# GpSimd instead of VectorE makes the low parts of A11 and A12 of the next weight pair in the input projection

## The chip, the core and the metric

The kernel runs on one core of one Trainium2 chip. The metric is the device time of one execution in microseconds (us). The kernel before takes 1175.36 us (median of 3 runs, 1175.01 to 1176.11). One further execution was profiled; its time stands in the table below. Engines are TensorE (PE, with its weight loads as PEld), VectorE (DVE), ScalarE (ACT), GpSimd (POOL) and SyncE (SP, which issues the loads).

## The reference, cut to what matters

One layer of an encoder with two head groups, a short gated convolution and a retention, on 1024 prompt frames, 16 meta tokens and 64 sample frames:

```
hn   = rmsnorm(h, norm_mix_w)
proj = hn @ w_in                       # 1024 x 3584: the input projection
xt, b, c, q, k, v, g = split(proj)
conv_out = b * conv3(c * xt)
q, k = rotary(q), rotary(k); o = retention(q, k, v, state)
ret_out = silu(g) * groupnorm(o)
h = h + [conv_out, ret_out] @ w_out
h = h + relu(rmsnorm(h) @ w_up)^2 @ w_down
```

The change touches the input projection alone. Everything is float32.

## The kernel before

**Products in three passes.** To multiply at float32 accuracy, each operand is split into a high part (rounded to the matmul's format) and a low part (the raw value less its high part). ScalarE makes high parts (`w_high`, L774, the instruction at L783), VectorE low parts (`w_low`, L1322, the instruction at L1332). A product is three matmuls: high by high, high by low, low by high (`passes`, L2063, instructions at L2065 to L2067).

**The input projection.** Columns of `w_in` are worked off in four iterations i (one per head of 128 columns) of three runs r. A run takes a pair of units: r = 0 takes k and q, r = 1 takes g and xt, r = 2 takes c and b. The first 768 tokens are multiplied by Strassen's scheme with seven products; the rest goes directly. The order of TensorE in a run is fixed:

```
BLOCKS = ["D0", "P1", "P2", "D1", "P6", "P5", "P7", "P3", "P4"]
```

D0 and D1 are the direct blocks (24 matmuls each, D0 of the weights A11 and A12, D1 of A21 and A22), each P is a product of 12 matmuls: P1 uses A11, P2 A12, P6 S2, P5 S1, P7 S3, P3 S4, P4 A22. S1 to S4 are sums of the four 128 x 512 weight blocks: S3 = A11 - A21, S1 = A21 + A22, S2 = A22 - S3, S4 = A12 - S2. GpSimd makes them (`weight_sums`, L1977, instructions L1982, L1985, L1988, L1992). Steps of the retention stand between the blocks of r = 1 and r = 2 (`AFTER`, L86): kC, kA, UC, UA and so on.

**Buffers.** The raw weights lie in `i_raw_*`, and the low parts of A21, A22 and the sums are made in place there. The low parts of A11 and A12 can't be: they are written over the high parts of S2 and S4 of the run before:

```
i_lo["A11"] = i_hi["S2"]
i_lo["A12"] = i_hi["S4"]
```

So the low part of the next A11 may be made once P6 has read S2, that of the next A12 once P3 has read S4. In the profile these two appear as `i_hi_S<-i_raw_A,i_hi_A` at L1332, and those of A21 and A22 as `i_lo_A<-i_raw_A,i_hi_A`.

**Who is ordered how.** Every engine works off its own list in order and waits on semaphores. VectorE's list in a run (`run`, L1545) is: low parts of A21 and A22, sum C11, low part of S2, of S1, of S3, of S4, sum C22 (`block_sum`, L1423, at L1434), sum C12 (L1437), with the evictions, the convolution and the retention steps between them. In r = 0 the evictions are rotary embeddings of k and q: three instructions that read a PSUM bank (L1393, L1395, L1396) and one that adds two SBUF tiles (L1397). The low part of the next A11 comes behind that of S4 (in the very first run behind C22), and that of the next A12 behind C12 (in r = 1 ahead of it). GpSimd's list in this stage is nothing but S3, S1, S2, S4 for every run: S3 waits for P7 of the run before (its buffer), S1 for the load of A22 and for C22, S2 for C12, S4 for P3. SyncE loads the next A11 after C11, the next A12 after S4, the next A21 after D1 and the next A22 after P4 (`run`, L646).

**Where TensorE waits.** `direct` (L2208) waits before matmul 1 and matmul 13 for the low part of its weight block, `product` (L2220) for that of its operand. P7 waits for the low part of S3, P3 for that of S4, P4 for C22, kA for the rotated k (k.C12), P1 in r = 1 for the rotated q (q.C21).

Of the kernel before, what the change touches and what calls it, by code (L numbers as in the profile page):

```python
# [29 lines left out]
F32 = mybir.dt.float32  # L30
F32R = mybir.dt.float32r
# [3 lines left out]
P = 128  # L35
# [41 lines left out]
I_RAW = ["A11", "A12", "A21", "A22"]  # L77
I_SUM = ["S3", "S1", "S2", "S4"]
I_HI = ["A11", "A12", "A21", "A22", "S3", "S1", "S2", "S4"]
I_LO = ["A11", "A12", "A21", "A22", "S2", "S1", "S3", "S4"]  # L80
EV_DVE = ["k.D0", "k.C11", "q.D1", "q.C22", "q.C21", "k.C12", "c.D0", "c.C11", "c.C12", "b.C21", "b.C22", "b.D1"]
EV_ACT = ["g.D0", "g.C11", "xt.D1", "xt.C22", "g.C12", "xt.C21"]
PIECES = 3
# [89 lines left out]
def build(nc, x_prompt, x_sample, state_conv, state_ret, meta_tokens, norm_mix_w, w_in, conv_w, ret_gn_w,  # L173
# [3 lines left out]
    with ctx:  # L177
# [9 lines left out]
        def sb(name, shape, at, dt=F32):  # L187
            return nc.alloc_sbuf_tensor_at(name, shape, dt, offset=at)
# [93 lines left out]
        i_low["S1"] = region(2048)  # L282
        i_low["S2"] = region(2048)
        end2 = place["at"]
        i_raw = {name: sb(f"i_raw_{name}", [P, 512], i_low[name]) for name in I_LO}
        i_lo = {name: sb(f"i_lo_{name}", [P, 512], i_low[name], F32R) for name in I_LO if name not in ("A11", "A12")}
        i_lo["A11"] = i_hi["S2"]
        i_lo["A12"] = i_hi["S4"]
        i_taps = {name: i_raw[{"P1": "A11", "P6": "S2", "P5": "S1"}[name]] for name in IN_TAPS}
# [15 lines left out]
        def sem(name):  # L305
            return ctx.enter_context(nc.semaphore(name))
# [26 lines left out]
        iw_sum = sem("iw_sum")  # L333
        iw_hi = sem("iw_hi")
        iw_ready = sem("iw_ready")
        blk_done = sem("blk_done")
        in_tap = sem("in_tap")
        in_sum = sem("in_sum")
# [116 lines left out]
        def blk(i, r, name):  # L455

            return i * (RUNS * NB) + (r + 1) * NB + BLOCKS.index(name) + 1
# [847 lines left out]
        def _(dve):  # L1305
# [16 lines left out]
            def w_low(i, r, name):  # L1322

                dve.wait_ge(iw_hi, n_part(I_HI, i, r, name))
                uses = {"A21": "S1", "A22": "S2", "S3": "S2", "S2": "S4"}
                if name in uses:
                    dve.wait_ge(iw_sum, n_part(I_SUM, i, r, uses[name]))
                if name == "A11":
                    dve.wait_ge(blk_done, blk(i, r - 1, "P6"))
                elif name == "A12":  # L1330
                    dve.wait_ge(blk_done, blk(i, r - 1, "P3"))
                dve.tensor_tensor(i_lo[name][:, :], i_raw[name][:, :], i_hi[name][:, :].bitcast(F32), ALU.subtract).then_inc(iw_ready, 1)  # L1332

            def w_low_next(i, r, name):
                if r + 1 < RUNS:
                    w_low(i, r + 1, name)
                else:
                    w_low(i + 1, 0, name)

            def tx_low(name, count):  # L1340
                dve.wait_ge(tx_hi_ready, count)
# [72 lines left out]
            for t in range(4, XTILES):  # L1414
                lo_parts(t)
                if t + 1 < XTILES:
                    normed(t + 1)
            w_low(0, 0, "A11")
            w_low(0, 0, "A12")
            tx_low("T1", 1)  # L1420
            dve.wait_ge(rope_in, 32)

# [122 lines left out]
            def run(i, r, first, last):  # L1545
                more = not (last and r + 1 == RUNS)

                def steps(place):
                    for name in AFTER.get((r, place), []):
                        if name in BY_DVE:  # L1550
                            take_step(i, name)

                w_low(i, r, "A21")
                w_low(i, r, "A22")
                if r == 2:
                    evict(i, "c", "D0")
                steps("D0")
                steps("P1")
                if first and r == 0:
                    evict(i, "k", "D0")  # L1560
                    tx_low("T2", 2)
                block_sum(i, r, "C11")
                w_low(i, r, "S2")
                if r == 0 and not first:
                    evict(i, "k", "D0")
                elif r == 2:
                    evict(i, "c", "C11")
                steps("P2")
                w_low(i, r, "S1")
                if first and r == 0:  # L1570
                    tx_low("T3", 3)
                    w_low(i, r, "S3")
                    tx_low("T4", 4)
                    w_low(i, r, "S4")
                    evict(i, "k", "C11")
                elif r == 0:
                    evict(i, "k", "C11")
                    w_low(i, r, "S3")
                    w_low(i, r, "S4")
                else:  # L1580
                    steps("D1")
                    w_low(i, r, "S3")
                    w_low(i, r, "S4")
                if r == 0:
                    evict(i, "q", "D1")
                if more and not (first and r == 0):
                    w_low_next(i, r, "A11")
                steps("P6")
                steps("P5")
                if last and r == 2:  # L1590
                    split_out(0)
                    split_out(1)
                block_sum(i, r, "C22")
                if first and r == 0:
                    w_low_next(i, r, "A11")
                if r == 0:
                    evict(i, "q", "C22")
                steps("P7")
                if last and r == 2:
                    mid_low(0)  # L1600
                elif r == 2:
                    conv(i, 0)
                if r != 1:
                    block_sum(i, r, "C12")
                if more:
                    w_low_next(i, r, "A12")
                if r == 1:
                    block_sum(i, r, "C12")
                if r == 0:
                    evict(i, "q", "C21")  # L1610
                    evict(i, "k", "C12")
                if r == 2:
                    evict(i, "c", "C12")
                    steps("P3")
                    if last:
                        conv(i, 0)
                    evict(i, "b", "C21")
                    if last:
                        split_out(2)
                        split_out(3)  # L1620
                        mid_low(1)
                        split_out(4)
                        split_out(5)
                        mid_low(2)
                    conv(i, 1)
                    evict(i, "b", "C22")
                    conv(i, 2)
                    evict(i, "b", "D1")
# [312 lines left out]
        def _(pool):  # L1941
# [33 lines left out]
                pool.tensor_tensor(buf[3], buf[3], buf[1], ALU.subtract).then_inc(hpart_sum, 1)  # L1975

            def weight_sums(i, r):  # L1977
                w = {name: i_raw[name][:, :] for name in I_LO}
                pool.wait_ge(iw_in["A11"], 16 * (i * RUNS + r + 1))
                pool.wait_ge(iw_in["A21"], 16 * (i * RUNS + r + 1))  # L1980
                pool.wait_ge(blk_done, blk(i, r - 1, "P7"))
                pool.tensor_tensor(w["S3"], w["A11"], w["A21"], ALU.subtract).then_inc(iw_sum, 1)  # L1982
                pool.wait_ge(iw_in["A22"], 16 * (i * RUNS + r + 1))
                pool.wait_ge(in_sum, summed(i, r - 1, "C22"))
                pool.tensor_tensor(w["S1"], w["A21"], w["A22"], ALU.add).then_inc(iw_sum, 1)  # L1985
                pool.wait_ge(in_sum, summed(i, r - 1, "C12"))
                pool.wait_ge(iw_sum, n_part(I_SUM, i, r, "S3"))
                pool.tensor_tensor(w["S2"], w["A22"], w["S3"], ALU.subtract).then_inc(iw_sum, 1)  # L1988
                pool.wait_ge(blk_done, blk(i, r - 1, "P3"))
                pool.wait_ge(iw_sum, n_part(I_SUM, i, r, "S2"))  # L1990
                pool.wait_ge(iw_in["A12"], 16 * (i * RUNS + r + 1))
                pool.tensor_tensor(w["S4"], w["A12"], w["S2"], ALU.subtract).then_inc(iw_sum, 1)  # L1992

            def group(g):
                d = {name: do_raw[:, D_OF[name], :] for name in D_OF}
# [45 lines left out]
            for n in range(PIECES):  # L2041
                token_parts(n)
            pool.wait_ge(hpart_out, 64 * PIECES)
            with pool.Fori(0, HEADS) as i:
                for r in range(RUNS):
                    weight_sums(i, r)
            for n in range(PAIRS):
                pair_parts(n)
            pool.wait_ge(ht_ready, TILES)
# [12 lines left out]
        def _(pe):  # L2062
# [145 lines left out]
            def direct(i, r, name):  # L2208
                un = 2 * r + (name == "D1")
                out = ps[IN_BANK[name]][:, 0:width(un)]  # L2210
                for kk in range(KT):
                    part = f"A{un % 2 + 1}{kk // 4 + 1}"
                    if kk % 4 == 0:
                        pe.wait_ge(iw_ready, n_part(I_LO, i, r, part))
                    k = kk % 4 * P
                    last = passes(out, i_hi[part][:, k:k + P], i_lo[part][:, k:k + P], hn_hi[:, kk, DIRECT:DIRECT + width(un)],
                                  hn_lo[:, kk, DIRECT:DIRECT + width(un)], start=kk == 0, stop=kk == KT - 1)
                last.then_inc(blk_done, 1)

            def product(i, r, name):  # L2220
                part, tokens = UP_OPERANDS[name]
                pe.wait_ge(iw_ready, n_part(I_LO, i, r, part))
                if name == "P1":
                    pe.wait_ge(v_taken, XTILES)
                elif name == "P6":
# [294 lines left out]
```

## Time and profile before

| what | value |
| --- | --- |
| median of 3 runs | 1175.36 us (1175.01 to 1176.11) |
| the profiled execution's own time | 1177.58 us |
| its span, first to last instruction | 1175.8 us |
| busy, PE / PEld / DVE / ACT / POOL | 1161.0 / 1061.5 / 931.1 / 548.0 / 379.9 us |
| granted TensorE clock | full in all 40 slices of the span |

The input projection is the stretch from about 68 us to 374 us of the span. Busy time is what an engine executed; a wait of an engine matters only where TensorE ends up waiting for it. The profile names for each idle stretch the instruction that ended it, and the views used below are the page's engine list, the table of waits, the instructions of one tile, and the timeline.

### The profile page before, as it was taken

Reading aid. Unit: us, or ns where it says so; the run is one execution under the profiler, and the core shown is the slowest. Engines: PE = TensorE matmul, PEld = TensorE weight load, DVE = VectorE, ACT = ScalarE, POOL = GpSimd, SP = SyncE. Lnnn points to the kernel's source line nnn. Section 1 sums busy time; section 2 is a strip of 40 time slices with the busy share of each in tenths; the row PEclk is TensorE's granted clock in tenths of the full one; section 3 lists DMA queues with packets and bytes.
Section 4 is the critical chain, followed back from the end, with each engine's and each line's share of the span. In section 5 each row is a group of like instructions: output and inputs, shape, how many; then the busy total and the mean of one; then the engine's idle time right before and its main releaser. Section 6 shows DMA issues by size and latency. Waiting matters only on the chain.

```text
span 1175.8 us, 20816 instructions
## 1 busy us (share of the span) xinstructions
PE 1161.0 (99%) x6346; PEld 1061.5 (90%) x6346; DVE 931.1 (79%) x1630; ACT 548.0 (47%) x1140; POOL 379.9 (32%) x282
## 2 busy tenths in 40 slices
PE   8999999999999999999999999999999999999998
PEld 6899999999999888979989989988998998998996
DVE  6467796887968754499898898898889889889877
ACT  7544434343254432546435435434534633643556
POOL 3401131112220045344343343343433333334303
PEclk9999999999999999999999999999999999999999
DMA  7631111211121441431021021021012112102204
GB/s 268 185 112 37 41 50 36 65 43 40 49 68 62 144 152 36 152 99 45 28 71 54 18 71 54 27 62 62 27 54 62 40 40 71 54 18 71 62 27 153
DMA packets 99714, 82.66 MB, mean 70 GB/s; under 512 B 9936, under 2 KB 82640, under 8 KB 99680
## 3 DMA queue, kind: packets, MB, share of 16 engines
q1 hardware_dynamic: 99392, 81.47, 22.3%
q10 hardware_dynamic: 288, 0.79, 0.2%
q8 instruction: 16, 0.26, 0.1%
q14 instruction: 18, 0.15, 0.0%
HBM read 70.95 MB, written 11.28 MB: 70 GB/s over the span
## 4 chain that ended last, share of the span: by engine, by line
PE 87%; DVE 6%; DMA 3%; issue 1%; ACT 1%; POOL 1%; SPq 1%; POOLq 0%; DVEq 0%; ACTq 0%
PE pp L2065 27%; PE pp L2067 27%; PE pp L2066 27%; PE pp L2071 1%; PE pp L2072 1%; DMA out<-ncs 1%; DVE wo_lo L1536 1%; PE pp L2085 1%; DMA h<-in_x_prompt 1%; DVE mid_lo L1543 1%; PE pp L2199 1%; PE pp L2188 1%; PE pp L2181 1%; PE pp L2198 1%; DMA xr<-in_x_prompt 0%
## 5 line engine op out<-in xcount | busy, mean ns | idle before, releaser
L1752 DVE TENSOR_TENSOR h<-pp,h 128x512 f32<-128x512 f32 x420 | 267.5, 680 | 6.0 <-PE pp L2067 5.9
L2065 PE MATMUL pp<-do_hi,fo_hi 128*128 128x512 f32 x452 | 177.0, 392 | 2.0 <-DVE fo_lo L1745 2.0
L2067 PE MATMUL pp<-do_hi,fo_lo 128*128 128x512 f32 x452 | 176.4, 390 | 0.0
L2066 PE MATMUL pp<-do_lo,fo_hi 128*128 128x512 f32 x452 | 176.4, 390 | 0.0
L2065 PE MATMUL pp<-mid_hi,fo_hi 128*128 128x384 f32 (+1 forms) x528 | 170.0, 322 | 0.0
L2067 PE MATMUL pp<-mid_hi,fo_lo 128*128 128x384 f32 (+1 forms) x528 | 170.0, 322 | 0.0
L2066 PE MATMUL pp<-mid_lo,fo_hi 128*128 128x384 f32 (+1 forms) x528 | 169.9, 322 | 0.0
L1059 ACT ACTIVATE fo_hi<-fo_flat 128x512 fp32r<-128x512 f32 x124 | 75.7, 625 | 115.9 <-POOL fo_flat L2025 60.9
L1701 DVE TENSOR_TENSOR fo_lo<-fo_flat,fo_hi 128x512 fp32r<-128x512 f32 x124 | 103.2, 854 | 6.3 <-ACT fo_hi L1059 6.3
L2065 PEld LDWEIGHTS pp<-do_hi,fo_hi 128*128 128x128 f32 x452 | 84.8, 188 | 22.8 <-DVE fo_lo L1745 3.1
L2067 PEld LDWEIGHTS pp<-do_hi,fo_lo 128*128 128x128 f32 x452 | 84.9, 188 | 18.1
L2066 PEld LDWEIGHTS pp<-do_lo,fo_hi 128*128 128x128 f32 x452 | 84.9, 188 | 17.0
L2065 PEld LDWEIGHTS pp<-mid_hi,fo_hi 128*128 128x128 f32 x528 | 99.1, 188 | 0.7
L2066 PEld LDWEIGHTS pp<-mid_lo,fo_hi 128*128 128x128 f32 x528 | 99.1, 188 | 0.6
L2067 PEld LDWEIGHTS pp<-mid_hi,fo_lo 128*128 128x128 f32 x528 | 99.1, 188 | 0.0
L2065 PE MATMUL pp<-hn_hi,i_hi_A 128*128 128x320 f32 (+3 forms) x288 | 94.5, 328 | 0.1
L1745 DVE TENSOR_TENSOR fo_lo<-fo_flat,fo_hi 128x512 fp32r<-128x512 f32 x109 | 78.9, 725 | 18.5 <-PE pp L2067 15.6
L2066 PE MATMUL pp<-hn_lo,i_hi_A 128*128 128x320 f32 (+3 forms) x288 | 92.1, 320 | 0.0
L1728 DVE TENSOR_TENSOR do_lo<-do_raw,do_hi 128x512 fp32r<-128x512 f32 x109 | 80.9, 769 | 13.8 <-POOL do_raw L2009 7.2
L1092 ACT ACTIVATE fo_hi<-fo_flat 128x512 fp32r<-128x512 f32 x109 | 63.4, 621 | 16.3 <-POOL fo_flat L2013 15.7
L1982 POOL TENSOR_TENSOR i_raw_S<-i_raw_A,i_raw_A 128x512 f32<-128x512 f32 x12 | 15.5, 1288 | 165.9 <-PE pp L2067 160.1
L783 ACT ACTIVATE i_hi_A<-i_raw_A 128x512 fp32r<-128x512 f32 x48 | 30.0, 631 | 81.2 <-DMA i_raw_A<-in_w_in 80.4
(293 smaller groups left out, 2775.5 us busy)
## 6 DMA issues: line engine op xcount, KB each, us to landing
fo_flat<-in_w_up SPq DMA_DIRECT2D x64, 256.0 KB, 2.9
do_raw<-in_w_down SPq DMA_DIRECT2D x49, 256.0 KB, 3.3
i_raw_A<-in_w_in SPq DMA_DIRECT2D x48, 256.0 KB, 3.1
xr<-in_x_prompt SPq DMA_DIRECT2D x8, 512.0 KB, 6.4
do_hraw<-in_w_down SPq DMA_DIRECT2D x15, 256.0 KB, 2.5
tx_raw_T<-tx_parts SPq DMA_DIRECT2D x3, 768.0 KB, 5.9
xt_parts<-fo_hraw SPq DMA_DIRECT2D x9, 256.0 KB, 2.9
xt_raw<-xt_parts SPq DMA_DIRECT2D x3, 768.0 KB, 8.5
```

The lines of the kernel that those rows point to most:

```text
L783: act.activation(i_hi[name][:, :], i_raw[name][:, :], ACT.Copy).then_inc(iw_hi, 1)
L1059: act.activation(fo_hi[:, at, :], fo_raw[:, at, :], ACT.Copy).then_inc(ww_hi, 1)
L1092: act.activation(fo_hi[:, A_AT[name], :], fo_raw[:, A_AT[name], :], ACT.Copy).then_inc(f_hi_ready, 1)
L1536: dve.tensor_tensor(wo_lo[sl], raw[m % 4], wo_hi[sl].bitcast(F32), ALU.subtract).then_inc(wo_ready, 1)
L1701: dve.tensor_tensor(fo_lo[:, at, :], fo_raw[:, at, :], fo_hi[:, at, :].bitcast(F32), ALU.subtract).then_inc(ww_ready, 1)
L1728: dve.tensor_tensor(do_lo[:, i, :], do_raw[:, i, :], do_hi[:, i, :].bitcast(F32), ALU.subtract).then_inc(d_ready, 1)
L1745: dve.tensor_tensor(fo_lo[:, at, :], fo_raw[:, i, :], fo_hi[:, i, :].bitcast(F32), ALU.subtract).then_inc(f_ready, 1)
L1752: dve.tensor_tensor(h_part(p, q), bank_of(p, q)[:, :], h_part(p, q), ALU.add).then_inc(dve_add, 1)
L1982: pool.tensor_tensor(w["S3"], w["A11"], w["A21"], ALU.subtract).then_inc(iw_sum, 1)
L2065: pe.matmul(out, a_hi, b_hi, start=start, stop=False, skip_group_check=again)
L2066: pe.matmul(out, a_hi, b_lo, start=False, stop=False, skip_group_check=again)
L2067: return pe.matmul(out, a_lo, b_hi, start=False, stop=stop, skip_group_check=again)
```

## The change

VectorE no longer makes the low parts of A11 and A12, neither ahead of the first run nor for the next run inside a run. GpSimd makes them: the first two ahead of its loop, the others behind S4 of each run but the last, the next A11 after P6 and the next A12 after P3. A semaphore of their own, `iw_early`, tells TensorE of them; D0 waits for it, P1 and P2 (which follow D0 and use the same blocks) no longer wait. VectorE's list loses the two instructions, so C12 directly follows what stood ahead of it. GpSimd's loop over four iterations becomes one over three and a written-out last one, whose last run has no next pair.

```diff
-I_LO = ["A11", "A12", "A21", "A22", "S2", "S1", "S3", "S4"]
+I_EARLY = ["A11", "A12"]
+I_LO = ["A21", "A22", "S2", "S1", "S3", "S4"]
...
+        iw_early = sem("iw_early")
...
@@ VectorE, w_low @@
-                if name == "A11":
-                    dve.wait_ge(blk_done, blk(i, r - 1, "P6"))
-                elif name == "A12":
-                    dve.wait_ge(blk_done, blk(i, r - 1, "P3"))
                 dve.tensor_tensor(i_lo[name][:, :], i_raw[name][:, :], i_hi[name][:, :].bitcast(F32), ALU.subtract).then_inc(iw_ready, 1)
...
@@ VectorE, ahead of the runs @@
-            w_low(0, 0, "A11")
-            w_low(0, 0, "A12")
             tx_low("T1", 1)
...
@@ VectorE, run @@
-                if more and not (first and r == 0):
-                    w_low_next(i, r, "A11")
                 steps("P6")
...
                 block_sum(i, r, "C22")
-                if first and r == 0:
-                    w_low_next(i, r, "A11")
...
-                if r != 1:
-                    block_sum(i, r, "C12")
-                if more:
-                    w_low_next(i, r, "A12")
-                if r == 1:
-                    block_sum(i, r, "C12")
+                block_sum(i, r, "C12")
...
@@ GpSimd @@
+            def w_low(i, r, name):
+                pool.wait_ge(iw_hi, n_part(I_HI, i, r, name))
+                pool.wait_ge(blk_done, blk(i, r - 1, "P6" if name == "A11" else "P3"))
+                pool.tensor_tensor(i_lo[name][:, :], i_raw[name][:, :], i_hi[name][:, :].bitcast(F32), ALU.subtract).then_inc(iw_early, 1)
+
+            def pair_sums(i, r, last):
+                weight_sums(i, r)
+                if not (last and r + 1 == RUNS):
+                    for name in I_EARLY:
+                        if r + 1 < RUNS:
+                            w_low(i, r + 1, name)
+                        else:
+                            w_low(i + 1, 0, name)
...
-            with pool.Fori(0, HEADS) as i:
+            w_low(0, 0, "A11")
+            w_low(0, 0, "A12")
+            with pool.Fori(0, HEADS - 1) as i:
                 for r in range(RUNS):
-                    weight_sums(i, r)
+                    pair_sums(i, r, False)
+            for r in range(RUNS):
+                pair_sums(HEADS - 1, r, True)
...
@@ TensorE, direct @@
                     if kk % 4 == 0:
-                        pe.wait_ge(iw_ready, n_part(I_LO, i, r, part))
+                        if part in I_EARLY:
+                            pe.wait_ge(iw_early, n_part(I_EARLY, i, r, part))
+                        else:
+                            pe.wait_ge(iw_ready, n_part(I_LO, i, r, part))
...
@@ TensorE, product @@
-                pe.wait_ge(iw_ready, n_part(I_LO, i, r, part))
+                if part in I_LO:
+                    pe.wait_ge(iw_ready, n_part(I_LO, i, r, part))
```

## Rows read from the trace of the kernel before

**Rows 1.** The page, busy time of each engine: us (share of the span) and instructions

```profile
PE 1161.0 (99%) x6346; PEld 1061.5 (90%) x6346; DVE 931.1 (79%) x1630; ACT 548.0 (47%) x1140; POOL 379.9 (32%) x282
```

**Rows 2.** Table of waits of TensorE's weight loads, 50 to 376 us: total, times, longest

```profile
PEld pp L2170 <- DVE kT L1397: 0.8, 1, 0.8
PEld pp L2065 <- DVE i_lo_A L1332: 0.7, 2, 0.4
PEld pp L2065 <- DVE pp L1434: 0.5, 1, 0.5
PEld pp L2065 <- DVE qT L1397: 0.3, 1, 0.3
```

**Rows 3.** Instructions on tile i_raw_A: count, ns min/median/max, first and last start; loads

```profile
L1332 DVE TENSOR_TENSOR i_hi_S<-i_raw_A,i_hi_A x24: 674/682/693, 57.3 to 347.0; 128x512 fp32r<-128x512 f32 x24
L1332 DVE TENSOR_TENSOR i_lo_A<-i_raw_A,i_hi_A x24: 677/1764/1782, 67.0 to 353.5; 128x512 fp32r<-128x512 f32 x24
L1982 POOL TENSOR_TENSOR i_raw_S<-i_raw_A,i_raw_A x12: 1270/1293/1301, 50.7 to 341.2; 128x512 f32<-128x512 f32 x12
...
L1988 POOL TENSOR_TENSOR i_raw_S<-i_raw_A,i_raw_S x12: 1297/1394/2277, 53.2 to 351.7; 128x512 f32<-128x512 f32 x12
...
DMA to landing us min/median/max: 2.8/3.1/9.8
```

**Rows 4.** Timeline of POOL and DVE, end of run i=1, r=0: start us, length us

```profile
171.21 1.30 POOL L1985 TENSOR_TENSOR i_raw_S<-i_raw_A,i_raw_A 128x512 f32<-128x512 f32 x1 [6.09 <-DMA i_raw_A<-in_w_in]
172.46 1.61 POOL L1988 TENSOR_TENSOR i_raw_S<-i_raw_A,i_raw_S 128x512 f32<-128x512 f32 x1
174.14 1.62 POOL L1992 TENSOR_TENSOR i_raw_S<-i_raw_A,i_raw_S 128x512 f32<-128x512 f32 x1
...
171.32 0.55 DVE L1396 TENSOR_TENSOR rot<-pp,sin_t 64x384 f32<-64x384 f32 x1
171.90 1.02 DVE L1397 TENSOR_TENSOR kT<-kT,rot 128x384 f32<-128x384 f32 x1
172.85 3.47 DVE L1332 TENSOR_TENSOR i_lo_A<-i_raw_A,i_hi_A 128x512 fp32r<-128x512 f32 x2
```

**Rows 5.** Timeline of run i=1, r=0 around the end of P6 and the start of P7

```profile
158.02 1.37 ACT L783 ACTIVATE i_hi_A<-i_raw_A 128x512 fp32r<-128x512 f32 x2 [3.42 <-DMA i_raw_A<-in_w_in]
...
159.21 0.34 PE L2067 MATMUL pp<-tx_hi_T,i_lo_S 128*128 128x384 f32 x1
...
159.59 0.56 DVE L1397 TENSOR_TENSOR kT<-kT,rot 128x384 f32<-128x384 f32 x1
160.07 1.28 DVE L1332 TENSOR_TENSOR i_lo_S<-i_raw_S,i_hi_S 128x512 fp32r<-128x512 f32 x2
...
161.49 0.34 PE L2065 MATMUL pp<-tx_hi_T,i_hi_S 128*128 128x384 f32 x1
```

**Rows 6.** Timeline of the very first run, i=0, r=0, and the start of the second

```profile
81.14 1.75 DVE L1342 TENSOR_TENSOR tx_lo_T<-tx_raw_T,tx_hi_T 128x1536 fp32r<-128x1536 f32 x1
...
86.61 1.29 POOL L1982 TENSOR_TENSOR i_raw_S<-i_raw_A,i_raw_A 128x512 f32<-128x512 f32 x1 [29.80 <-PE pp L2067]
...
87.13 1.12 DVE L1397 TENSOR_TENSOR qT<-qT,rot 128x320 f32<-128x320 f32 x1
88.18 0.55 DVE L1434 TENSOR_TENSOR pp<-pp,i_raw_S 128x384 f32<-128x384 f32 x1
...
88.78 0.44 PE L2065 MATMUL pp<-tx_hi_T,i_hi_A 128*128 128x384 f32 x1 [0.16 <-DVE pp L1434]
...
97.66 0.66 PE L2170 MATMUL pp<-ident,kT 128*128 128x128 f32 x4 [0.43 <-DVE kT L1397]
```

**Rows 7.** Timeline: run i=1, r=1 behind the lows; end of P4 of i=1, r=2

```profile
186.46 0.69 DVE L1501 TENSOR_TENSOR sm<-pp,hc 128x512 f32<-128x512 f32 x1 [1.88 <-PE pp L2188]
...
221.43 0.33 PE L2067 MATMUL pp<-tx_hi_T,i_lo_A 128*128 128x384 f32 x1
...
221.90 0.54 DVE L1460 TENSOR_TENSOR mid<-pp,mid 128x384 f32 x1
```

More of the change, by code:

```diff
@@ L284, in build @@
         end2 = place["at"]
-        i_raw = {name: sb(f"i_raw_{name}", [P, 512], i_low[name]) for name in I_LO}
-        i_lo = {name: sb(f"i_lo_{name}", [P, 512], i_low[name], F32R) for name in I_LO if name not in ("A11", "A12")}
+        i_raw = {name: sb(f"i_raw_{name}", [P, 512], i_low[name]) for name in I_EARLY + I_LO}
+        i_lo = {name: sb(f"i_lo_{name}", [P, 512], i_low[name], F32R) for name in I_LO}
         i_lo["A11"] = i_hi["S2"]
@@ L1327, in w_low @@
                     dve.wait_ge(iw_sum, n_part(I_SUM, i, r, uses[name]))
-                if name == "A11":
-                    dve.wait_ge(blk_done, blk(i, r - 1, "P6"))
-                elif name == "A12":
-                    dve.wait_ge(blk_done, blk(i, r - 1, "P3"))
                 dve.tensor_tensor(i_lo[name][:, :], i_raw[name][:, :], i_hi[name][:, :].bitcast(F32), ALU.subtract).then_inc(iw_ready, 1)
[L1334 to L1338, printed above, removed]
             def tx_low(name, count):
@@ L1977, in weight_sums @@
             def weight_sums(i, r):
-                w = {name: i_raw[name][:, :] for name in I_LO}
+                w = {name: i_raw[name][:, :] for name in I_EARLY + I_LO}
                 pool.wait_ge(iw_in["A11"], 16 * (i * RUNS + r + 1))
```

## The prediction

> **What bounds the kernel now.** Read the engine list first: TensorE is busy 1161.0 us of the span of 1175.8, VectorE 931.1 [rows 1]. The kernel is bound by TensorE nearly everywhere, so an instruction taken off VectorE is worth only the TensorE waits that it caused. Next the table of waits of TensorE's weight loads over the input projection (a weight load stands ahead of each matmul, so it shows a stall first): all that VectorE makes TensorE wait there is 0.8 + 0.7 + 0.5 + 0.3 = 2.3 us [rows 2]. That caps the gain. It is 0.2% of 1175.36, which is about what a measurement of this kernel can tell from no change.
>
> Then the tile view, for durations. The 24 low parts that move take VectorE 682 ns each, at most 693. The equal ones of A21 and A22 take 1764 ns in the median [rows 3]. Those run beside GpSimd's sums, and that difference decides this case.
>
> The timeline says how the two engines get in each other's way. L1396, which reads a PSUM bank, keeps its 0.55 us beside GpSimd's 171.21 to 172.51. L1397, which reads two SBUF tiles, starts at 171.90 and is through only some 0.4 us after that sum's end. The two lows after it take 3.47 us instead of 2 x 0.68 = 1.36, while GpSimd's sums stretch to 1.61 and 1.62 us [rows 4]. So a VectorE instruction with two SBUF inputs and a GpSimd sum take turns: one that comes while the other runs is held to its end, then does its work. Each turn of GpSimd in a row of such VectorE instructions costs VectorE about 1.2 us.
>
> **The change, part by part.**
>
> *Removed from VectorE:* 24 instructions of 0.68 us, two for each of the twelve runs; 16 us of busy time. Nearly none lies on TensorE's path:
> - In the transitions r = 2 to r = 0, the convolution and the evictions behind the removed low of A12 look like a full queue, but their first link, the eviction of b.C21, waits for P4. P4's last pass ends at 221.76 and the eviction starts at 221.90 [rows 7]. What VectorE saves ahead of it becomes idle time. So the two D1 stalls (0.7 us in rows 2) stay.
> - In r = 1, VectorE waits for TensorE behind the lows anyway (1.88 us ahead of sm [rows 7]).
> - In r = 0 to r = 1, the chain up to the rotated k ends in L1397, which is held by GpSimd's S1 (started by the landing of A22) whether it comes at 171.3 or 171.9 [rows 4].
> - Only in the very first run does VectorE trail TensorE all the way: P4 late by the 0.5 us in rows 2, P1 of the second run by 0.3, kA by 0.8.
>
> *Added to GpSimd:* the same 24 subtractions. No row shows GpSimd writing this format. The nearest rows are its sums of the same shape, 1293 ns in the median, 1270 the least, 2277 the greatest [rows 3]. I take 1.3 us and keep 1.27 and 2.28 as ends.
>
> The same rows give 682 ns on VectorE and 1293 on GpSimd, 0.61 us more for each. The Trainium skill, GPSIMD Engine Reference, section 4.1 Engine selection, speaks against the move: it wants elementwise work on a tile on VectorE and calls GpSimd about twice as slow for two inputs. By that alone the change would cost 24 x 0.61 = 15 us; this holds only if TensorE waited for each of them, and the rows of the next two points show that it does not.
>
> *The deadlines of the moved parts.* A12's low may start after P3 and is wanted by the second half of D0. Between lie P4 and twelve matmuls of D0. A product lasts about 2.1 us (from P6's last pass at 159.21 to P7's first at 161.49 is P5 and one pass [rows 5]), so nearly 4 us for 1.3 us of work; even 2.28 fits. A11's low starts after P6, three products earlier still. Ahead of the first run GpSimd starts them when ScalarE's high parts are there, about when VectorE did (57.3 [rows 3]), and its sums follow some 5 us later, still ahead of D0. Cost: nothing.
>
> *GpSimd's list.* S3 of the next run now stands behind A12's low: from after P7 to after P3, plus 1.3. S3 is then ready some 2.6 us behind P3. S1 after it waits for A22, which SyncE loads after P4: 2.1 + 3.1 us landing [rows 3] = 5.2 us behind P3. So S1, and with it S2, S4, VectorE's lows of A21 and A22 and the loads that hang on S4, keep their times. No DMA moves. The written-out last iteration and the new semaphore lie in GpSimd's idle time (380 of 1176 us busy [rows 1]); cost nothing while that cover holds.
>
> *The new collisions.* These are what the change puts on the path. Take r = 0 of i = 1 [rows 5]. P6's last pass ends at 159.55, A11's high part is there (ScalarE is through at 159.39), so GpSimd's low comes at about 159.6. VectorE has just begun L1397 (159.59) and then has the lows of S3 and S4 (160.07, 1.28 us for both). In turns: GpSimd runs from 160.07 to 161.36, S3's low ends at 161.36 + 0.56 = 161.92. P7 wants it and stands at 161.49 now. It starts at about 161.95: 0.46 us late. (If GpSimd goes first, 0.55; if VectorE keeps the port for all three, 0.) S4's low comes at 162.5, ahead of P3; A11's low of 0.68 is gone from ahead of C22, which ends about 0.5 late with more than that to spare before P4. The same order stands in i = 2 and 3: 3 x 0.46 = +1.4 us.
>
> In the first run, P6 ends while VectorE is within the low part of T4 (81.14 to 82.89). GpSimd takes the next turn to 84.2, S4's low is 1.2 us later, the rotation of q.D1 no longer meets S3's sum (L1397 1.12 us at 87.13 becomes 0.5), C22 starts at 88.8 instead of 88.18. P4 moves from 88.78 to about 89.4 [rows 6]: +0.6. After that VectorE has gained the two lows, 1.2 us, and rotated q and k are in time for P1 and kA: the stalls of 0.3 and 0.8 [rows 2] go; I count 1.0 of their 1.1, since kA was left with little to spare. Sum of this place: 0.6 - 1.0 = -0.4 us. Bounds: -1.0 (P4 not later) to +0.6 (nothing given back).
>
> In r = 1 the meeting of A11's low with S4's low holds VectorE for at most 1.3 us, which the 1.88 us of waiting takes up. In r = 2 VectorE is through with its lows by then; S3's sum no longer meets the first convolution, which gains nothing for TensorE, as said.
>
> **Sum:** -0.4 + 1.4 = +1.0 us on the profiled execution, 1177.58 to 1178.6 (span 1175.8 to 1176.8). That execution lies 2.2 us above the median of the runs; carried to the median, 1175.36 + 1.0 = **1176.4 us**. This is no change that a measurement can tell.
>
> **The rivals.**
>
> *GpSimd's turn comes after VectorE's row.* If VectorE's back-to-back lows keep the port, P7 is not late, and only the first run's effect is left: -0.4, at best -1.0: 1175.0 (1174.3 to 1175.4). For it: L1397 starts just ahead of GpSimd's low [rows 5]. Against it: in the two lows of 3.47 us, GpSimd got a turn between them [rows 4]. Chance 0.2.
>
> *GpSimd's low part is slow.* It writes the rounded format, which none of its instructions here does. At 2.28 us, 1 us more than taken, P7 is 1.46 late three times and P4 in the first run 1.6, with 1.0 given back: 4.4 + 0.6 = +5.0: 1180.4, slower. It decides from about 1.64 us: 0.34 more at four places brings +1.0 to +2.4. Against it: VectorE writes the rounded format as fast as the plain one, 682 ns [rows 3] beside L1397's ordinary pace of 0.56 for 384 columns [rows 5]. Chance 0.12.
>
> *The whole cap is gained.* All four kinds of waits in rows 2 go: -2.3, 1173.1. This needs the D1 stalls to hang on VectorE's count of instructions, against the eviction that starts 0.14 us behind P4 [rows 7]. Chance 0.05. Even this is at the edge of what counts as faster.
>
> **How the numbers follow.** The forecast has the remaining 0.63. It, the first rival and half of the third lie within 0.2% (1173.0 to 1177.7), as does a little of the second: same 0.85. Slower 0.11, the larger part of the second rival. Faster 0.04. The range runs from the first rival's best end, 1174.3, to 1178.8: three times 0.55 and +0.6 give +2.25, 1177.6, and a low part of 1.8 us adds some more. Outside lie the third rival and the slow half of the second, and some of the scatter of the runs.
>
> **What would show it.** In the profile after: 24 GpSimd instructions of `i_hi_S<-i_raw_A,i_hi_A` near 1.3 us; P7 of r = 0 in i = 1 to 3 waiting 0.4 to 0.5 us for VectorE's low of S3; those lows and L1397 ahead of them lengthened; the waits for L1397 (kA, P1) gone; P4 of the first run later by 0.6 us; the two D1 stalls still there; S1 still started by a load. The prediction is wrong if the GpSimd lows take over 1.6 us, if the table of waits shows none for S3's low, if D0 waits for GpSimd, or if the stretch from the first D0 to the end of the projection changes by over 2 us either way.

## The result, and the profile after

Over 21 runs of each, the changed kernel takes 1177.76 us in the median (1175.44 to 1179.72), the kernel before 1175.44 (1174.19 to 1177.07): a ratio of 1.0016, 95% interval 1.0009 to 1.0022. That is 2.3 us by the medians, inside the 0.2% that the forecast called no change, and on the side that it named. The interval leaves out 1, so it is a small loss all the same, clear of the scatter of these runs. The profiled execution took 1179.35 us, 1.8 more than the one of before.

The engine list of the page, as in [rows 1], and the tile view of the raw weights, as in [rows 3]:

```profile
PE 1161.3 (99%) x6346; PEld 1061.5 (90%) x6346; DVE 924.4 (79%) x1606; ACT 548.0 (47%) x1140; POOL 412.5 (35%) x306
```

```profile
L1978 POOL TENSOR_TENSOR i_hi_S<-i_raw_A,i_hi_A x24: 1271/1290/1783, 57.3 to 346.4; 128x512 fp32r<-128x512 f32 x24
L1963 POOL TENSOR_TENSOR i_raw_S<-i_raw_A,i_raw_A x12: 1277/1296/1611, 59.8 to 347.7; 128x512 f32<-128x512 f32 x12
```

The 24 low parts are on GpSimd now (L1978), at 1290 ns in the median: as long as its sums. VectorE lost 24 instructions of 0.68 us, 16.4 us, but its busy time fell only by 931.1 - 924.4 = 6.7. Added up one by one, its remaining instructions became 7.7 us longer; the other 2.0 us are no loss, since the records of neighbours overlap by some 0.08 us, and a removed instruction takes that much less out of the busy time. The groups that grew most are the low parts of the S tiles (3.3 us), the twelve small TENSOR_SCALARs of the last section (3.2), the rotation of q (2.3) and the low parts of A21 and A22 (1.2); the convolution lost 1.7. The low parts of the S tiles took VectorE 687 ns at most before, and after:

```profile
L1330 DVE TENSOR_TENSOR i_lo_S<-i_raw_S,i_hi_S x48: 675/683/1790, 77.2 to 364.2; 128x512 fp32r<-128x512 f32 x48
```

The table of waits of the weight loads over the same stretch as [rows 2], and below it that of the matmuls themselves (a weight load that is in time can stand ahead of a matmul that is not):

```profile
PEld pp L2064 <- issue: 2.1, 3, 0.8
PEld pp L2064 <- DVE pp L1424: 1.0, 1, 1.0
PEld pp L2204 <- DVE mid L1520: 0.7, 1, 0.7
PEld pp L2064 <- DVE i_lo_A L1330: 0.6, 2, 0.4
```

```profile
PE pp L2064 <- DVE i_lo_S L1330: 0.7, 2, 0.4
PE pp L2064 <- DVE pp L1424: 0.6, 1, 0.6
PE pp L2064 <- ACT i_raw_S L878: 0.5, 1, 0.5
PE pp L2204 <- DVE mid L1520: 0.3, 1, 0.3
```

The waits for L1397 (L1389 here), rotated k and q, are gone. The wait of P4 in the first run (`pp L1434`, now L1424) has grown from 0.5 to 1.0. New is `i_lo_S`, the low part of S3 that P7 wants. The third late P7, that of i = 2, is the row that names ScalarE; its releaser is inferred. The row "issue" of the weight loads, three times with 2.1 us in all, is these same three late P7: the weight loads sit idle for 0.65 to 0.82 us ahead of them.

The timeline at P7 of i = 1, r = 0, against [rows 5]:

```profile
159.19 1.60 POOL L1978 TENSOR_TENSOR i_hi_S<-i_raw_A,i_hi_A 128x512 fp32r<-128x512 f32 x1 [6.57 <-ACT i_hi_A L785]
...
159.07 0.56 DVE L1389 TENSOR_TENSOR kT<-kT,rot 128x384 f32<-128x384 f32 x1
159.55 2.39 DVE L1330 TENSOR_TENSOR i_lo_S<-i_raw_S,i_hi_S 128x512 fp32r<-128x512 f32 x2
...
161.57 0.41 PE L2064 MATMUL pp<-tx_hi_T,i_hi_S 128*128 128x384 f32 x1 [0.36 <-DVE i_lo_S L1330]
```

L1389 keeps its 0.56 us, GpSimd is held (1.60 for 1.29), then the two lows of VectorE take 2.39 us where they took 1.28. That is the collision foreseen. The first of the two, S3's, alone, and below it the same place of i = 2:

```profile
159.55 1.79 DVE L1330 TENSOR_TENSOR i_lo_S<-i_raw_S,i_hi_S 128x512 fp32r<-128x512 f32 x1
...
235.55 1.30 POOL L1978 TENSOR_TENSOR i_hi_S<-i_raw_A,i_hi_A 128x512 fp32r<-128x512 f32 x1 [5.82 <-ACT i_hi_A L785]
...
235.58 1.68 DVE L1389 TENSOR_TENSOR kT<-kT,rot 128x384 f32<-128x384 f32 x1
```

S3's low ends at 161.33, and P7 starts 0.24 us later. At i = 2 GpSimd starts just ahead of L1389, keeps its 1.30, and it is L1389 that is held, to 1.68; S3's low comes after it.

The first run, against [rows 6]:

```profile
82.30 1.63 POOL L1978 TENSOR_TENSOR i_hi_S<-i_raw_A,i_hi_A 128x512 fp32r<-128x512 f32 x1 [17.29 <-PE pp L2066]
...
82.69 1.79 DVE L1330 TENSOR_TENSOR i_lo_S<-i_raw_S,i_hi_S 128x512 fp32r<-128x512 f32 x1
...
88.53 0.56 DVE L1424 TENSOR_TENSOR pp<-pp,i_raw_S 128x384 f32<-128x384 f32 x1
...
89.14 0.44 PE L2064 MATMUL pp<-tx_hi_T,i_hi_A 128*128 128x384 f32 x1 [0.63 <-DVE pp L1424]
...
97.08 0.60 PE L2169 MATMUL pp<-ident,kT 128*128 128x128 f32 x4
```

S4's low takes 1.79 us beside GpSimd's A11 low; the rotation of q no longer meets S3's sum; C22 ends 0.35 later, P4 comes late (0.36 by these times, 0.48 counted from the first D0, which starts 0.12 earlier here). After that kA (L2169) starts without a wait.

To add this up, the start of each block of TensorE was taken from the trace, relative to the first D0, and set against the first profile of before. The table gives by how much the delay grows at a block (us; minus: it shrinks; what grows or shrinks elsewhere is in the last column alone). P7 is that of r = 0 in i = 1, 2, 3; "D1 (3,2)" is the second direct product of i = 3, r = 2; "P2 (0,1)" stands for kA, the step before it.

| profile | P4 (0,0) | P1 (0,1) | P2 (0,1) | P7, i = 1 / 2 / 3 | D1 (3,2) | end of projection |
|---|---|---|---|---|---|---|
| changed kernel | +0.48 | -0.32 | -0.68 | +0.52 / +0.69 / +0.52 | +0.55 | +1.89 |
| e5, before again | 0 | 0 | 0 | 0 / 0 / 0 | +0.51 | +0.51 |
| e6, changed again | +0.48 | -0.32 | -0.68 | +0.59 / +0.69 / +0.52 | 0 | +1.13 |
| e12, changed, longer list | +0.47 | -0.33 | -0.68 | +0.59 / +0.50 / +0.51 | 0 | +1.41 |
| e1, A12 alone | -0.32 | -0.06 | 0 | 0 / 0 / 0 | +0.49 | -0.33 |
| e2, A11 alone | +0.48 | -0.33 | 0 | +0.61 / +0.51 / +0.53 | +0.17 | +2.24 |
| e3, A11 behind P7 | 0 | -0.33 | +0.12 | 0 / 0 / 0 | +0.49 | +0.06 |
| e4, idle subtraction | +0.48 | 0 | 0 | +0.61 / +0.52 / +0.51 | +0.52 | +3.03 |
| e7, A12 alone again | -0.32 | -0.05 | 0 | 0 / 0 / 0 | +0.27 | -0.53 |
| e8, S3 before A12 | 0 | -0.32 | +0.10 | 0 / 0 / 0 | 0 | +0.03 |
| e9, S3, A11, A12 | 0 | -0.32 | -0.68 | 0 / 0 / 0 | 0 | +1.59 |
| e10, early in first run only | +0.47 | -0.32 | -0.07 | 0 / 0 / 0 | +0.19 | +0.22 |
| e11, e7 with longer list | -0.32 | -0.05 | 0 | 0 / 0 / 0 | 0 | -0.77 |

One step was not foreseen: D1 (3,2), +0.55. There the transpose tA (L2204) waits for VectorE behind the lows of A21 and A22, which wait for GpSimd's S1, which waits for the landing of A22.

### The profile page after: what moved, and what is told of

It is laid out like the page before. It is cut to its first block, busy times and chain, and to the rows that moved or that the text cites. A ratio compares the mean times of both kernels' runs of the same rounds, so it can differ in the third digit from the quotient of the medians.

```text
span 1177.4 us, 20769 instructions
## 1 busy us (share of the span) xinstructions
PE 1161.3 (99%) x6346; PEld 1061.5 (90%) x6346; DVE 924.4 (79%) x1606; ACT 548.0 (47%) x1140; POOL 412.5 (35%) x306
## 4 chain that ended last, share of the span: by engine, by line
PE 85%; DVE 6%; DMA 3%; issue 2%; POOL 1%; ACT 1%; SPq 1%; DVEq 0%; POOLq 0%; ACTq 0%
PE pp L2064 26%; PE pp L2066 26%; PE pp L2065 26%; PE pp L2070 1%; PE pp L2071 1%; DMA out<-ncs 1%; PE pp L2084 1%; DMA h<-in_x_prompt 1%; PE pp L2198 1%; PE pp L2187 1%; PE pp L2197 1%; DVE wo_lo L1526 1%; PE pp L2180 1%; DVE mid L1460 1%; DVE i_lo_S L1330 0%
## 5 line engine op out<-in xcount | busy, mean ns | idle before, releaser
L1978 POOL TENSOR_TENSOR i_hi_S<-i_raw_A,i_hi_A 128x512 fp32r<-128x512 f32 x24 | 33.4, 1394 | 179.4 <-PE pp L2066 154.3
```

The lines of the kernel that those rows point to most:

```text
L1978: pool.tensor_tensor(i_lo[name][:, :], i_raw[name][:, :], i_hi[name][:, :].bitcast(F32), ALU.subtract).then_inc(iw_early, 1)
```

## The experiments

Each ratio below is to runs of the kernel before that were taken beside the experiment, whose medians differ: 1177.20 us for e1 to e4, 1176.63 for e5 to e8, 1177.56 for e9 to e12.

The theory: the loss is GpSimd's A11 low, started behind P6, taking a turn ahead of VectorE's S3 low; the gain is in the first run alone. Rivals: the loss comes from GpSimd making the parts at all (a later signal, the longer list), or from A12's low; or the step at D1 (3,2) belongs to the change.

### The parts alone: e1 and e2

e1 leaves A11's low with VectorE, e2 A12's:

```diff
-I_EARLY = ["A11", "A12"]
+I_EARLY = ["A12"]        # e1
+I_EARLY = ["A11"]        # e2
```

> GpSimd makes the low part of A12 alone, VectorE that of A11 as before. Theory (the loss is GpSimd's low of A11 taking a turn ahead of VectorE's low of S3): P7 of r = 0 isn't late in i = 1 to 3, and in the first run S3's sum, now behind P3, no longer meets the rotation of q.D1, so P4 (0.4 us), P1 (0.3) and kA (0.7) are on time: about -1.4 us against before, 1174.0. Rival (the loss comes from GpSimd's list: S3 and the sums behind it later, or the written-out last iteration): both are here too, so +0.5 to +2 against before and no shorter P4 wait.

> GpSimd makes the low part of A11 alone, VectorE that of A12 as before. Theory: P7 of r = 0 is 0.5 us late in each of i = 1 to 3, P4 of the first run 0.5 late, and of the first run's gain only part comes back since VectorE keeps A12's low: +1.6 to +2.0 us against before. Rival (GpSimd's list): A12's low does not stand ahead of S3 here, so no loss or only a small one, 0 to +0.5.

Measured: e1 1178.37 us, ratio 1.0011 (1.0002 to 1.0020); e2 1179.42, ratio 1.0019 (1.0010 to 1.0028). In the blocks e2 has all three late P7 and the late P4, e1 none of them. So the loss belongs to A11, as the theory says. Two expectations failed. e1's gain at P1 and kA did not come (0.06 us of 1.0); its GpSimd makes S3's sum behind A12's low, and there the sum meets the rotation of q of C22, which the same kernel's timeline shows:

```profile
90.04 1.29 POOL L1976 TENSOR_TENSOR i_raw_S<-i_raw_A,i_raw_A 128x512 f32<-128x512 f32 x1
...
90.42 1.32 DVE L1397 TENSOR_TENSOR qT<-qT,rot 128x384 f32<-128x384 f32 x1
```

And e1's time is above before although its projection ends 0.33 earlier; that loss lies behind the projection (below).

### The place of A11's low, and the collision without the change: e3 and e4

```diff
-  pool.wait_ge(blk_done, blk(i, r - 1, "P6" if name == "A11" else "P3"))
+  pool.wait_ge(blk_done, blk(i, r - 1, "P7" if name == "A11" else "P3"))   # e3, on the changed kernel
```

```diff
+  def no_use(i):                                             # e4, on the kernel before
+      pool.wait_ge(iw_hi, n_part(I_HI, i, 1, "A11"))
+      pool.wait_ge(blk_done, blk(i, 0, "P6"))
+      pool.tensor_tensor(u[:, 0:512], hn_hi[:, 0, 0:512].bitcast(F32), hn_hi[:, 1, 0:512].bitcast(F32), ALU.subtract)
...
   weight_sums(i, r)
+  if r == 0:
+      no_use(i)
```

> As the changed kernel, but GpSimd's low of A11 waits for P7 in place of P6. Theory: it no longer meets VectorE's lows of S3 and S4, P7 of r = 0 is on time in i = 1 to 3; in the first run it takes the place of S3's sum beside the rotation of q.D1, so P4 is late as before, and P1 and kA come on time: about -1.0 us against before, 1174.4, and 2 to 3 us under the changed kernel. Rival (GpSimd's list): the list is even later, so no better than the changed kernel, +2.

> The kernel before, with one GpSimd subtraction of no use (128x512, two SBUF tiles that don't change in this stage, a result that nothing reads) behind P6 in r = 0 of each i; all low parts stay with VectorE. Theory: the collision alone costs the time: P7 0.5 us late in i = 1 to 3, P4 of the first run 0.5 to 0.6 late and nothing given back: about +2 us against before. Rival (only the dependence on GpSimd's result costs): nothing waits for it, so 0.

Measured: e3 1176.85 us, ratio 0.9995 (0.9986 to 1.0004); e4 1180.52, ratio 1.0028 (1.0018 to 1.0038). The timeline of e3 at the same place, then that of e4:

```profile
163.70 1.30 POOL L1978 TENSOR_TENSOR i_hi_S<-i_raw_A,i_hi_A 128x512 fp32r<-128x512 f32 x1 [10.12 <-PE pp L2066]
...
159.92 1.29 DVE L1330 TENSOR_TENSOR i_lo_S<-i_raw_S,i_hi_S 128x512 fp32r<-128x512 f32 x2
```

```profile
161.05 1.69 POOL L1997 TENSOR_TENSOR u<-hn_hi 128x512 f32<-128x512 f32 x1 [5.89 <-PE pp L2074]
...
161.50 2.39 DVE L1332 TENSOR_TENSOR i_lo_S<-i_raw_S,i_hi_S 128x512 fp32r<-128x512 f32 x2
```

With A11's low behind P7, VectorE's lows take 1.29 us again and no P7 is late, though GpSimd still makes all 24 parts from a written-out list. With the kernel before and a subtraction that nothing waits for, they take 2.39 us and every late P7 is there, with the same late P4. So the collision alone makes these delays; the dependence on GpSimd and its longer list do not.

### Both kernels again: e5 and e6

> The kernel before once more, for a second profile of it. In question is the step of +0.5 us at the second direct product (D1) of i = 3, r = 2, which stands in the profile after and in four of the experiments beside the first profile of before: there the load of A22 into the run before it landed 3.3 us after its issue, in the others 3.6 to 3.9. If that step is chance in the landing (my theory), this profile can show it too: A22 issued to its sum over 3.5 us and D1 of (3,2) about 0.5 us late beside the first profile, no other block of the projection moved by over 0.15 us. If the step is the change's doing, this profile repeats the 3.3 us and no block moves. Time: equal to before, ratio 1.000 within 0.001.

> The changed kernel once more, for a second profile and on the chip of the other three. Theory (GpSimd's A11 low part takes a turn ahead of VectorE's S3 low part): P4 of the first run +0.5, P1 and kA of the second together -1.0, P7 of r = 0 in i = 1 to 3 +0.5 to +0.7 each, as in its first profile; a step at D1 of (3,2) only if the load of A22 lands late. Chance in the profiles would show as other places or sizes. Time 1.0 to 2.3 us above before.

Measured: e5 1176.73 us, ratio 1.0003 (0.9994 to 1.0012); e6 1178.30, ratio 1.0014 (1.0005 to 1.0023). The step at D1 (3,2) is in the second profile of before, +0.51, and not in the second one of the changed kernel. In e5 A22's load, S1 behind it and the late transpose read:

```profile
347.19 0.37 SPq L584 DMA_DIRECT2D i_raw_A<-in_w_in  x1
...
351.10 1.30 POOL L1985 TENSOR_TENSOR i_raw_S<-i_raw_A,i_raw_A 128x512 f32<-128x512 f32 x1 [8.58 <-DMA i_raw_A<-in_w_in]
...
356.67 0.66 PE L2205 MATMUL pp<-ident,on 128*128 128x128 f32 x4 [0.29 <-DVE mid L1530]
```

From issue to S1 it is 3.91 us here, 3.27 in the first profile of before (issued at 347.18, S1 at 350.45), 3.94 in the first of the changed kernel, 3.10 in e6. The step goes with the landing and not with the change. The fourteen profiles bear it out: where S1 starts 3.01 to 3.29 us after the issue there is no step, at 3.57 (e2, e10) it is 0.17 and 0.19, at 3.66 (e7) 0.27, and at 3.88 to 3.94 it is 0.49 to 0.55. What is left at the end of the projection in the three profiles of the changed order is 1.89 - 0.55 = 1.34, 1.13 and 1.41 us.

### GpSimd's order: e8, e9 and e10

e8 gives GpSimd A12's low alone and puts the next run's S3 ahead of it; e9 does so with both lows; e10 is the changed kernel with P6 kept for A11's low ahead of the second run of i = 0 only, P7 elsewhere. The edits are shortened here.

```diff
   weight_sums(i, r)            # without S3
-  w_low(next, "A11"), w_low(next, "A12")
+  first_sum(next)              # S3: e8, e9
+  w_low(next, "A11")           # e9 alone
+  w_low(next, "A12")
...
-  blk(i, r - 1, "P6" if name == "A11" else "P3")
+  blk(i, r - 1, ("P6" if i == 0 and r == 1 else "P7") if name == "A11" else "P3")   # e10
```

> As e7, and GpSimd makes the next run's sum S3 ahead of A12's low part, not behind it. In e1 the sum, pushed behind A12's low part, met the rotation of q in C22's place (L1397, 1.32 us), and so ate what VectorE had saved. Theory of turns: here the sum meets q of D1 as in before, so P4 of the first run stays where it was (within 0.15 us), q of C22 takes 0.56 us, and kA comes 0.6 to 0.8 us earlier; no late P7; end of the projection -0.7 us. Time 0.7 us below before, if the FFN keeps its time. If order among GpSimd's instructions doesn't matter, the projection ends as in e7.

> As the changed kernel, but GpSimd's order for the next run is the sum S3, then A11's low part, then A12's, so none of them starts before P7. Theory of turns: no P7 late (as in e3), P4 of the first run where it was in before (as in e8, within 0.15 us), P1 of the second run -0.3, kA -0.2 to -0.7 more, D1 of (2,0) -0.2 to -0.3; end of the projection -0.7 to -1.3 beside before where A22's load of (3,1) lands as early, 0.5 more where it doesn't. If the loss came from GpSimd making the parts at all and not from where its turns fall, P7 stays late by 0.5 at three places. Time 0.5 to 1.3 us below before.

> As the changed kernel, but A11's low part waits for P7 everywhere save ahead of the second run of i = 0, where it waits for P6 as in the change. Theory: the first run as in the changed kernel (P4 +0.5, P1 -0.3, kA -0.7), D1 of (2,0) -0.3, no late P7 of r = 0 in i = 1 to 3; end of the projection -0.8 beside before (+0.5 where A22's load of (3,1) lands late). This separates the gain of the first run from e3, which lost kA's share by moving A11's low part there too. Time 0.4 to 1.3 us below before.

Measured: e8 1178.81 us, ratio 1.0017 (1.0008 to 1.0026); e9 1178.50, ratio 1.0009 (1.0000 to 1.0018); e10 1176.71, ratio 0.9992 (0.9983 to 1.0002). The times of e8 and e9 missed: both were expected below before and lie above it, e8 for what it loses behind the projection (next section). P4 and P7 went as the theory of turns says in all three. kA did so only in e9. The timelines show why: first e10, where kA is late, then e6, where it isn't.

```profile
96.08 1.29 POOL L1969 TENSOR_TENSOR i_raw_S<-i_raw_A,i_raw_S 128x512 f32<-128x512 f32 x1
...
96.11 1.68 DVE L1389 TENSOR_TENSOR kT<-kT,rot 128x384 f32<-128x384 f32 x1
```

```profile
95.93 1.71 POOL L1969 TENSOR_TENSOR i_raw_S<-i_raw_A,i_raw_S 128x512 f32<-128x512 f32 x1
95.94 0.56 DVE L1389 TENSOR_TENSOR kT<-kT,rot 128x384 f32<-128x384 f32 x1
```

The last link to kA, L1389, meets GpSimd's S2. Where it starts 0.11 (e12) or 0.07 us ahead (first profile of the changed kernel) to 0.01 behind (e6) it takes 0.56 us and GpSimd is held; where it starts 0.03 behind (e10) it is held, 1.68. The gain of 0.68 us at kA hangs on a few hundredths of a microsecond, and of the three profiles of the changed order one has it by 0.11 us, one by 0.07 and one with nothing to spare.

e9 also showed a cost that no reasoning had: D1 of r = 0 in i = 1 to 3 comes 0.72 (0.85 with its second half), 0.98 and 0.77 us late. The table of waits of e9's weight loads, then its timeline ahead of i = 2:

```profile
PEld pp L2067 <- DVE i_lo_A L1330: 3.4, 3, 1.4
```

```profile
218.33 3.16 POOL L1981 TENSOR_TENSOR i_hi_S<-i_raw_A,i_hi_A 128x512 fp32r<-128x512 f32 x2
...
218.83 1.52 DVE L1460 SCALAR_TENSOR_TENSOR mid<-u,cw,mid 128x384 f32 x1
...
229.86 1.29 DVE L1330 TENSOR_TENSOR i_lo_A<-i_raw_A,i_hi_A 128x512 fp32r<-128x512 f32 x2 [0.17 <-issue]
```

GpSimd's lows now hold the convolution (L1460, 1.52 us where 0.62 is its pace), later links meet S1 and S2 in another order, and the lows of A21 and A22 start at 229.86 instead of 228.64. So S3 first is not the better order. e10 has the lowest median beside before, but its interval takes in 1; no version that is shown to beat both was found.

### The loss of A12 alone behind the projection: e7, e11 and e12

e7 is e1 without the second wait for A11's low ahead of P1. e11 is e7, and e12 the changed kernel, with three small matmuls more at the start, which come out as six instructions (6352 on PE for 6346):

```diff
-  if part not in I_EARLY:
+  if part in I_LO and part != "A11":        # e7, on e1
       pe.wait_ge(iw_ready, n_part(I_LO, i, r, part))
...
   keep_warm(3)
+  for _ in range(3):                        # e11, e12
+      keep_warm(1)
   transposed_x(0)
```

> As e1 (GpSimd makes A12's low part alone), but TensorE's list has no second wait for A11's low part ahead of P1, so it is as long as in the changed kernel. In the projection as e1: P4 of the first run -0.3, no late P7, end of the projection -0.3 or better. e1 lost 2 us after that, over the FFN loop in steps of 0.1 us. If that hung on the length of TensorE's list, the FFN steps go here and the time is 0.3 to 1.4 us below before; if it hung on A12's move or on the chip, they stay and the time is again about 1 us above before.

> As e7 (A12's low part alone on GpSimd), with three small matmuls more among those that keep TensorE busy while it waits for the first input: TensorE's list is three instructions longer ahead of every loop, with the start of D0 within 0.5 us of where it was. e1, e7 and e8 all lost 1.6 to 2.0 us over the FFN loop, at the jump back of each turn, and 0.9 after the last store, with no operand late. If this hangs on where the loop lies in TensorE's memory, the steps change here (gone, or of another size). If it hangs on A12's move, they stay as in e7: f0 to the last FFN matmul +1.7 beside before, the tail +0.9, and the time again 1.5 us above before.

> The changed kernel with the same three small matmuls. Projection as in the change (+1.1 to +1.9). If where the loop lies in TensorE's memory sets the time of the jump back, the FFN loop, which took the same in the changed kernel as in before within 0.2 us, may be 1.5 to 2 us longer or shorter here; if not, it takes the same again, and the time is 1.7 to 2.3 us above before.

Measured: e7 1178.19 us, ratio 1.0013 (1.0004 to 1.0022); e11 1178.03, ratio 1.0004 (0.9995 to 1.0013); e12 1178.43, ratio 1.0005 (0.9996 to 1.0015). e7 told nothing of the wait: the lists of e1 and e7 came out equally long, so it is e1 once more. From the first matmul of the FFN's down projection to the last, e1, e8, e7 and e11 take 2.00, 1.64, 1.66 and 2.01 us more than the first profile of before, and 0.91 to 0.93 more from there to the end; the changed kernel takes -0.02, 0.21 and 0.45 more (first profile, e6, e12), and 0.05 at the end. The kernel before itself took 0.23 more in its second profile (e5), so that is scatter. The waits of the weight loads between 540 and 1170 us, of e11 and then of before:

```profile
PEld pp L2076 <- issue: 4.8, 18, 0.5
```

```profile
PEld pp L2065 <- issue: 2.6, 14, 0.2
```

No operand is late there; TensorE waits for its own instructions: in before 14 times, once a turn of the loop (42.7 us) at its jump back, 0.17 to 0.20 us each; in e11 0.27 to 0.31 each in most turns, and at four places more. Six instructions more on its list changed nothing in either kernel, so that it is where the loop lies on TensorE's list is not borne out. What in the A12-only kernels lengthens the jump stays open. For the question here it is enough that the changed kernel doesn't have it. Between the projection and the down projection the profiles differ as well, from 1.95 us less than the first profile of before (e11) to 3.44 more (e9), the changed kernel by -0.24, -0.75 and -0.18 and e5 by -0.36. What sets this stays open; it is as large as anything measured here, so the argument rests on the blocks of the projection and not on the span of one profile.

## Why the prediction was right

**What bounds it, and the cap.** Right: VectorE's 16 us were worth next to nothing, TensorE's busy time is unchanged, and what moved are single waits of under 0.7 us.

**The new collisions at P7.** Foreseen as 3 x 0.46 = +1.4; measured 1.73 us in the first profile after, 1.80 in e6, 1.60 in e12. The place, the instruction and the order (S3's low behind GpSimd's turn) were right, and e3 and e4 show the cause. The size was 0.04 to 0.23 short at each. The turns came as the step had them: S3's low ended 2.2 to 2.4 us behind P6's last pass at all nine places of these three profiles, where the step had 2.37 (159.55 to 161.92). Too small was the last link, from the end of S3's low to P7: the step gave it 0.03 us, and it is 0.24 at every late P7. The largest, 0.69 at i = 2 in the first profile and in e6, is the order that the step had in brackets, GpSimd first, at 0.55.

**The first run.** Foreseen as +0.6 at P4 and -1.0 at P1 and kA, sum -0.4; measured +0.48, -0.32 and -0.68, sum -0.52. But "kA was left with little to spare" was truer than the text knew: L1389 comes behind S2 by 0.23 us in e3, 0.11 in e8 and 0.03 in e10, and none of the three has the 0.68. That the changed order got it is luck in part: e6 has it with nothing to spare.

**What costs nothing.** GpSimd's low at 1.3 us: 1290 ns. D0 did not wait for GpSimd, and S1 is still started by the load of A22 (3.40 us of idle time ahead of it at i = 3, put down to the DMA). The two D1 stalls stayed by their kind (0.6 for 0.7), with up to 0.34 us less at one place in some profiles (D1 of i = 2, r = 0 in the first profile after, e1, e3, e6 and e11; not in e12, the same kernel in the projection). That S3's sum may slide behind the lows free of charge held here; e9 shows that this was a property of the order and no rule: with the lows behind S3, D1 loses 0.7 to 1.0 us three times.

**The sum.** +1.0 foreseen; 1.13 to 1.41 us at the end of the projection, chance landing of A22 set aside (with it 1.89 in the first profile, just under the 2 us that the text named as a sign of being wrong). The timed difference is larger, 2.3 us over 21 runs (1.1 to 2.6 by the interval) and 1.7 in e6 (0.6 to 2.7 by the interval); it holds the projection's share, and what lies above that in the medians was not located in a profile. The median of 1177.76 stands 1.4 us above the forecast's 1176.4. That it fell inside the range is luck in part, since the upper end was reasoned from later P7 and a slower low part, and neither makes up that distance. And "no change that a measurement can tell" was too strong: 21 runs of each tell it.

**The Trainium skill's rule**, GPSIMD Engine Reference, section 4.1: the ratio is borne out (1290 ns on GpSimd beside 682 on VectorE), and as a price of 15 us it isn't, since TensorE waited for none of the 24 parts. What TensorE waited for was VectorE, held by GpSimd.

**The rivals.** GpSimd's turn behind VectorE's row: fell at 159.55, 2.39 us for two lows. GpSimd's low slow in the rounded format: fell, 1290 ns. The whole cap gained: fell, only 1.0 of the 2.3 us went (P1 and kA).

## What to carry to other kernels

Moving an elementwise instruction from VectorE to GpSimd does not take it out of VectorE's time if both read two SBUF tiles: here 7.7 of 16.4 us came back as longer VectorE instructions. Its price is set by what VectorE does at that moment and which TensorE block waits for it, so it pays to choose the start (behind P7 instead of P6 took away all three stalls). A gain that hangs on which of two engines starts first, by hundredths of a microsecond, is no gain to build on: before keeping such a change, profile both kernels twice.

## What was unexpected of the hardware

A VectorE instruction with one tensor and a per-partition scalar, both small and in SBUF, was held too (so was its kind at other places: the twelve of them took 3.2 us more in all). In the changed kernel beside GpSimd's low of A12 at 346.42 (1.29 us):

```profile
346.65 1.08 DVE L1511 TENSOR_SCALAR small<-small,hc 128x4 f32<-128x4 f32 x1
```

The same instruction of before took 0.23 us. So it is not the size of the operands that decides. Two such instructions that start together don't both stretch: at S2 and L1389 one runs at its own pace and the other is held, and which one turned between a start of L1389 0.01 us behind S2 (e6) and 0.03 us behind it (e10). And one 512-column load issued at the same point of the same program was usable after 3.27 us in one profile of the kernel before and after 3.91 in the other, enough to move TensorE by 0.5 us.
